# Key searches moved beside the score products, and memory's keys and values reordered

**Profile.** One profiled execution on the slowest core, in us unless ns is written; L12 is line 12 of the kernel. 1 busy time (PEld: TensorE's weight loads), 2 busy tenths in 40 slices (PEclk: granted clock), 3 DMA queues, 4 the chain that ended last, 5 costly groups with the idle time before them and its releaser, 6 DMA issues. The chain is left out here.

```text
span 3538.6 us, 53675 instructions
## 1 busy us (share of the span) xinstructions
PE 3268.6 (92%) x18869; PEld 2886.5 (82%) x18869; DVE 2359.9 (67%) x4070; ACT 974.3 (28%) x1683; POOL 1084.1 (31%) x752
## 2 busy tenths in 40 slices
PE   8879998796999999998999998979998998799989
PEld 6569997575999999998999997757886767578867
DVE  7566565647888988867888886476774324367741
ACT  2322222103333333333333333361120012312100
POOL 5111110341222222214433333304554432045544
PEclk9889999897999999999999999999999998699999
DMA  4000000223777777789999992103332320033323
GB/s 155 18 1 2 1 1 1 75 81 119 240 254 266 240 279 253 253 284 334 354 348 351 341 329 84 48 25 99 97 98 70 93 69 12 16 98 96 99 70 98
DMA packets 214327, 508.81 MB, mean 144 GB/s; under 512 B 18534, under 2 KB 102646, under 8 KB 210588
## 3 DMA queue, kind: packets, MB, share of 16 engines
q1 hardware_dynamic: 155420, 322.15, 27.0%
q0 software_dynamic: 36864, 134.23, 11.2%
q10 hardware_dynamic: 21888, 50.34, 3.7%
HBM read 454.21 MB, written 52.44 MB: 143 GB/s over the span
## 5 line engine op out<-in xcount | busy, mean ns | idle before, releaser
L177 PE MATMUL ev_acc<-ev_w_high,ev_high 128*128 128x384 f32 x1024 | 343.3, 335 | 9.2 <-DVE ev_w_low L2363 9.2
L178 PE MATMUL ev_acc<-ev_w_low,ev_high 128*128 128x384 f32 x1024 | 343.1, 335 | 0.0
L179 PE MATMUL ev_acc<-ev_w_high,ev_low 128*128 128x384 f32 x1024 | 343.0, 335 | 0.0
L177 PE MATMUL up_ps<-ffn_high,up_high 128*128 128x512 f32 x704 | 276.3, 392 | 5.8 <-DVEq L648 5.8
L2313 POOL DMA_INDIRECT ev_rows<-in_v,ev_list x128 | 178.2, 1392 | 328.9 <-DVE ev_row_sum L2368 316.7
L178 PE MATMUL up_ps<-ffn_low,up_high 128*128 128x512 f32 x704 | 275.1, 391 | 0.0
L179 PE MATMUL up_ps<-ffn_high,up_low 128*128 128x512 f32 x704 | 274.9, 391 | 0.0
L177 PE MATMUL eu_ps<-norm_unit_high,eu_high 128*128 128x384 f32 x768 | 265.6, 346 | 0.0
L172 POOL TENSOR_TENSOR up_low<-normed,up_high 128x1024 fp32r<-128x1024 f32 x88 | 211.3, 2401 | 177.1 <-DVE up_high L167 177.1
L179 PE MATMUL eu_ps<-norm_unit_high,eu_low 128*128 128x384 f32 x768 | 257.8, 336 | 0.0
L178 PE MATMUL eu_ps<-norm_unit_low,eu_high 128*128 128x384 f32 x768 | 257.5, 335 | 0.0
(11 more groups left out here) (602 smaller groups left out, 8397.8 us busy)
## 6 DMA issues: line engine op xcount, KB each, us to landing
normed<-in_u SPq DMA_DIRECT2D x128, 512.0 KB
mixed<-in_v SPq DMA_DIRECT2D x128, 512.0 KB, 6.5
normed<-in_w_up SPq DMA_DIRECT2D x88, 512.0 KB, 3.5
expert_act<-mixed ACTq DMA_DIRECT2D x128, 192.0 KB
expert_gates<-eu_gates ACTq DMA_DIRECT2D x24, 1024.0 KB, 6.6
expert_scores<-expert_gates SPq DMA_DIRECT2D x16, 1536.0 KB, 11.9
ev_act<-expert_act SPq DMA_DIRECT2D x128, 192.0 KB, 5.8
in_w_raw<-in_w_in SPq DMA_DIRECT2D x20, 512.0 KB, 3.5
```

The costliest lines, as they stand in the source:

```text
L177: nc.tensor.matmul(out, w_high.bitcast(F32R), x_high.bitcast(F32R), start=start, stop=False)
L178: nc.tensor.matmul(out, w_high.bitcast(F32R), x_low.bitcast(F32R), start=False, stop=False)
L179: return nc.tensor.matmul(out, w_low.bitcast(F32R), x_high.bitcast(F32R), start=False, stop=stop)
```

**Starting point.**

| what | us |
| --- | --- |
| median of three runs | 3555.51 |
| the profiled execution | 3540.71 |
| its span in the profile | 3538.6 |
| TensorE busy in the span | 3268.6 (92%) |
| VectorE busy in the span | 2359.9 (67%) |
| last score products begin | 798.90 |
| first search of the first block's rows begins (VectorE) | 803.17 |
| gates of the first block are written (VectorE) | 861.78 |
| first load of the first table is issued | 862.97 |
| first product with that table begins | 879.89 |

**Computes.**

```python
# experts, per token: 8 heads, two halves of 128 keys each, 16 kept
q = (xb @ wq).reshape(T, PEER_HEADS, 2, PEER_KHALF)
s = jnp.einsum('thpc,hpnc->thpn', q, keys)
v1, i1 = lax.top_k(s[:, :, 0], PEER_TOPK)
v2, i2 = lax.top_k(s[:, :, 1], PEER_TOPK)
cand = (v1[..., :, None] + v2[..., None, :]).reshape(T, PEER_HEADS, 256)
sc, pos = lax.top_k(cand, PEER_TOPK)
gate = softmax(sc)                       # idx: the keys' numbers at pos
act = gelu(einsum('td,thkd->thk', xb, u_tab[idx]))
out = einsum('thk,thkd->td', gate * act, v_tab[idx])

# memory (256 rows), for each of two layers
kv = rms_norm(mem, mem_norm_g) @ w_kv
k, v = jnp.split(kv, 2, axis=-1)
k = rms_norm(k, qk_norm_g[1])            # per head of 64
```

**Patch.**

- The first block's key searches of rows 0 to 13 are taken by VectorE inside `peer_scores`, two rows at a time, in every second tile from the fifth on and once after the last; rows 14 and 15 stay in the next stage.
- The memory is multiplied by its gain at once and goes into the products without its norm's root. Each key is multiplied by the root afterwards on GpSimd, ahead of the key's own norm; each value as it is copied out on ScalarE, by the root turned to one column per row. The order of TensorE's and ScalarE's work, and of the loads, is new.
- The first two tiles of the first expert table are loaded once the first layer's values are done, one stage earlier.

```diff
+                def best_keys(r):
+                    dve.wait_ge(kept, r + 2)
+                    topk.first_rows(dve, range(r, r + 2))
+
...
+                    if j >= 4 and j % 2 == 0:
+                        best_keys(j - 4)
+                best_keys(tiles - 4)
...
+        self.first_less = c.y[:, 8:10, :].rearrange("p a (r k) -> p (a r) k", k=KEYS)
...
+    def first_rows(self, dve, rows):
+
+        nc, best, where = self.nc, self.best, self.where
+        values = lambda r: self.scores[:, 0, r, :]
+        rest = lambda r: self.first_less[:, r % 8, :]
+        for r in rows:
+            ins = nc.vector.max(best[:, r, 0:8], values(r))
+        self.done(dve, ins)
+        for r in rows:
+            nc.vector.max_index(where[:, r, 0:8], best[:, r, 0:8], values(r))
+        for r in rows:
+            ins = nc.vector.match_replace(rest(r), best[:, r, 0:8], values(r), NEG)
+        self.done(dve, ins)
+        for r in rows:
+            ins = nc.vector.max(best[:, r, 8:16], rest(r))
+        self.done(dve, ins)
+        for r in rows:
+            ins = nc.vector.max_index(where[:, r, 8:16], best[:, r, 8:16], rest(r))
+        self.done(dve, ins)
+
+    FIRST_ROWS = 2 * HEADS - 2
...
+        if t:
+            self.two_rounds(dve, lambda r: self.scores[:, t, r, :], self.less, best, where, pause)
+        else:
+            self.first_rows(dve, range(self.FIRST_ROWS, 2 * HEADS))
         both = best[:, :, :].rearrange("p (h a) k -> p h a k", a=2)
...
                 for n in range(2):
-                    sp.dma_start(wk[n][:, :, :, :], a[f"w_mem_k{n}"].rearrange("j p k n -> p j k n")).then_inc(w_loaded[n], 16)
-                    sp.dma_start(wv[n][:, :, :], a[f"w_mem_v{n}"][0]).then_inc(w_loaded[n], 16)
+                    sp.dma_start(wk[n][:, :, :, :], a[f"w_mem_k{n}"].rearrange("j p k n -> p j k n")).then_inc(k_loaded[n], 16)
+                for n in range(2):
+                    sp.dma_start(wv[n][:, :, :], a[f"w_mem_v{n}"][0]).then_inc(v_loaded[n], 16)
+                sp.wait_ge(value_done, 1)
+                for b in range(2):
+                    table.load(sp, 0, b)
...
-                    pool_s.ends(nc.gpsimd.tensor_tensor(c.mem_k[n][:, :, :], c.mem_k[n][:, :, :], key_inv[n][:, :, :], ALU.mult), f"key{n}")
+                    pool.wait_ge(rooted, 1)
+                    pool.wait_ge(key_copied, n + 1)
+                    nc.gpsimd.tensor_tensor(c.mem_k[n][:, :, :], c.mem_k[n][:, :, :], inv[:, :].unsqueeze(1).to_broadcast([P, 2, MEM]),
+                                            ALU.mult).then_inc(key_rooted, 1)
+                    pool.wait_ge(key_raised, n + 1)
+                    nc.gpsimd.tensor_tensor(c.mem_k[n][:, :, :], c.mem_k[n][:, :, :], key_inv[n][:, :, :], ALU.mult).then_inc(key_normed, 1)
...
+                def scale(n):
+                    for k in range(DT):
+                        ins = nc.scalar.activation(scaled[n][:, k, :], mem[:, k, :], ACT.Copy, scale=col(c, f"mem{n}", k))
+                    ins.then_inc(scaled_made, 1)
+
+                def copy_key(n):
+                    act.wait_ge(key_done, n + 1)
+                    nc.scalar.activation(c.mem_k[n][:, :, :], ps_k[n][:, :, :], ACT.Copy).then_inc(key_copied, 1)
+
+                def square_key(n):
+                    act.wait_ge(key_rooted, n + 1)
+                    nc.scalar.activation(key_sq[n][:, :, :], c.mem_k[n][:, :, :], ACT.Square).then_inc(key_squared, 1)
+
+                def root_key(n):
+                    act.wait_ge(key_summed, n + 1)
+                    nc.scalar.activation(key_log[n][:, :, :], ps_len[:, :, :], ACT.Ln, scale=1.0 / HEAD, bias=eps[:, 0:1]).then_inc(key_logged, 1)
+                    act.wait_ge(key_logged, n + 1)
+                    nc.scalar.activation(key_inv[n][:, :, :], key_log[n][:, :, :], ACT.Exp, scale=-0.5).then_inc(key_raised, 1)
+
+                def gain_key(n):
+                    act.wait_ge(key_normed, n + 1)
+                    nc.scalar.activation(c.mem_k[n][:, :, :], c.mem_k[n][:, :, :], ACT.Copy, scale=col(c, f"mem_k{n}")).then_inc(key_kept, 1)
+
+                def keep_values(n):
+                    act.wait_ge(value_done, n + 1)
+                    for t in range(MT):
+                        ins = nc.scalar.activation(c.mem_v[n][:, t, :], ps_v[n][:, t, :], ACT.Copy, scale=inv_t[:, t:t + 1])
+                    ins.then_inc(value_kept, 1)
+
                 nc.scalar.preload_act_table_set("natural_log_exp_and_others")
                 for g in range(2):
                     act.wait_ge(h_turned, g + 1)
                     nc.scalar.activation(h_n[:, g * 512:(g + 1) * 512], ps_h[:, :, :].rearrange("p a b -> p (a b)"), ACT.Copy).then_inc(h_kept, 1)
                 act.wait_ge(mem_loaded, 16)
-                act_s.ends(nc.scalar.activation(sq[:, :, :], mem[:, :, :], ACT.Square), "sq")
-                pe_s.wait(act, 0, "sum")
-                pool_s.wait(act, 0, "eps")
-                act_s.ends(nc.scalar.activation(log[:, :], ps_sum[:, 0:MEM], ACT.Ln, scale=1.0 / D, bias=eps[:, 0:1]), "log")
-                act_s.wait(act, 0, "log")
-                act_s.ends(nc.scalar.activation(inv[:, :], log[:, :], ACT.Exp, scale=-0.5), "inv")
-                pool_s.wait(act, 0, "unit")
+                scale(0)
+                nc.scalar.activation(sq[:, :, :], mem[:, :, :], ACT.Square).then_inc(squared, 1)
+                scale(1)
+                act.wait_ge(summed, 1)
+                act.wait_ge(eps_set, 1)
+                nc.scalar.activation(log[:, :], ps_sum[:, 0:MEM], ACT.Ln, scale=1.0 / D, bias=eps[:, 0:1]).then_inc(logged, 1)
+                act.wait_ge(logged, 1)
+                nc.scalar.activation(inv[:, :], log[:, :], ACT.Exp, scale=-0.5).then_inc(rooted, 1)
+                copy_key(0)
+                act.wait_ge(root_turned, 1)
+                nc.scalar.activation(inv_t[:, :], ps_inv[:, :, 0], ACT.Copy).then_inc(root_kept, 1)
+                square_key(0)
+                copy_key(1)
+                root_key(0)
+                square_key(1)
+                gain_key(0)
+                root_key(1)
+                gain_key(1)
+                topk.raise_(act, 0)
+                act.wait_ge(root_kept, 1)
                 for n in range(2):
-                    for k in range(DT):
-                        ins = nc.scalar.activation(scaled[n][:, k, :], mem[:, k, :], ACT.Copy, scale=col(c, f"mem{n}", k))
-                    act_s.ends(ins, f"scaled{n}")
-                for n in range(2):
-                    pe_s.wait(act, 0, f"k{n}")
-                    act_s.ends(nc.scalar.activation(key_sq[n][:, :, :], ps_k[n][:, :, :], ACT.Square), f"key_sq{n}")
-                    act_s.ends(nc.scalar.activation(c.mem_k[n][:, :, :], ps_k[n][:, :, :], ACT.Copy), f"key{n}")
-                    pe_s.wait(act, 0, f"v{n}")
-                    act_s.ends(nc.scalar.activation(c.mem_v[n][:, :, :], ps_v[n][:, :, :], ACT.Copy), f"v{n}")
-                for n in range(2):
-                    pe_s.wait(act, 0, f"len{n}")
-                    act_s.ends(nc.scalar.activation(key_log[n][:, :, :], ps_len[n][:, :, :], ACT.Ln, scale=1.0 / HEAD, bias=eps[:, 0:1]), f"key_log{n}")
-                    act_s.wait(act, 0, f"key_log{n}")
-                    act_s.ends(nc.scalar.activation(key_inv[n][:, :, :], key_log[n][:, :, :], ACT.Exp, scale=-0.5), f"key_inv{n}")
-                for n in range(2):
-                    pool_s.wait(act, 0, f"key{n}")
-                    act_s.ends(nc.scalar.activation(c.mem_k[n][:, :, :], c.mem_k[n][:, :, :], ACT.Copy, scale=col(c, f"mem_k{n}")), f"gain{n}")
-                topk.raise_(act, 0)
+                    keep_values(n)
...
+                def key(n):
+                    pe.wait_ge(k_loaded[n], 16)
+                    pe.wait_ge(scaled_made, n + 1)
+                    for j in range(2):
+                        for k in range(DT):
+                            mm = nc.tensor.matmul(ps_k[n][:, j, :], wk[n][:, j, k, :], scaled[n][:, k, :], start=(k == 0), stop=(k == DT - 1))
+                    mm.then_inc(key_done, 1)
+
+                def length(n):
+                    pe.wait_ge(key_squared, n + 1)
+                    if n:
+                        pe.wait_ge(key_logged, n)
+                    nc.tensor.matmul(ps_len[:, :, :], c.ones64[:, :], key_sq[n][:, :, :], start=True, stop=True).then_inc(key_summed, 1)
+
+                def value(n, t):
+                    pe.wait_ge(v_loaded[n], 16)
+                    for k in range(DT):
+                        mm = nc.tensor.matmul(ps_v[n][:, t, :], scaled[n][:, k, t * P:(t + 1) * P], wv[n][:, k, :], start=(k == 0), stop=(k == DT - 1))
+                    return mm
+
                 for g in range(2):
                     if g:
                         pe.wait_ge(h_kept, g)
                     for k in range(4):
                         mm = nc.tensor.transpose(ps_h[:, k, :], c.h[:, 4 * g + k, 0:P], c.ident[:, :])
```

(110 more changed lines are left out.)

**Predicted.** A chain of stages with barriers, the first-choice stage set by VectorE's searches and memory's keys: 10 us off that stage, 3.5 us from the early table, less 2 us of late weights, about 12 us, giving 3542 us, between 3524 and 3551.

**After the run.** Faster: a run takes 0.61% less time than it did.

The changed kernel took 3529.06 us (median of four runs, 3526.64 to 3530.90), beside 3553.80 us for the kernel before: a ratio of 0.9939, 95% interval 0.9921 to 0.9956. A second set of runs of the same two kernels gave 3531.86 beside 3551.71 us, 0.9947, interval 0.9929 to 0.9965. By these ratios it is faster by 19 to 22 us, 0.5 to 0.6%; the medians themselves lie 24.7 and 19.9 us apart. The two profiled executions differ by less: spans of 3525.9 and 3538.6 us.

The account below looks back on a forecast made before the run.

Parts of the forecast that it names:

- Two chains end the stage, and VectorE's expert numbers come near 840 instead of 855 us.: Stage of the first choice: without the searches VectorE's numbers come near 840 us, not 855.3, so memory's chain decides alone.
- Memory's products start near 813 us and the stage ends near 852 instead of 862 us.: Same stage: without the root, memory's products start near 813 us, not 825.68; the stage ends 10 us earlier.
- The score products lose 2 us to late weights.: Score products, beside the moved searches: tiles that also carry the unit norm have less room; 2 us allowed as loss.
- The table's first tiles save 3.5 us.: Start of the next stage: first two tiles already loaded, saving 3.5 us between the load's issue and the first transposes.
- About 12 us, or 0.3%, survive, most likely within 0.5%.: Whole kernel: TensorE is full afterwards, so about 12 us should survive; within 0.5% 0.65, faster by over 0.5% 0.31.
- The time, 3542 us, between 3524 and 3551.: Whole kernel: predicted time of the changed kernel, 3542 us, with its range.
- The other way that was named: Score and memory products: searches delay high parts in every second tile by 2 us or more, early load delays memory: 3562 us.

**Why the prediction was right in its range and too small in its sum.**

The main cause of the shorter time is that the stage of the first choice had two chains of almost equal length, the searches on VectorE and memory's keys on the other engines, and both were shortened together. Counted from the first score product to the first product with the first expert table, the kernel before needs 190.0 us and the changed one 174.3. With only the searches put back it is 182.2 us, with only memory's old order put back 187.8, with only the early table load taken away 178.9. These losses of 7.9, 13.5 and 4.6 us make 26.0, more than the whole 15.7, as happens where two chains end side by side: shortening one alone uncovers the other. With memory's old order VectorE stood idle for 21.06 us behind its finished searches. Memory's change was put back only as a whole, so what the later root, the new order of work and the new order of loads gave each is not known.

- *Two chains end the stage, and VectorE's expert numbers come near 840 instead of 855 us.* Right: they came at 841.93 us.
- *Memory's products start near 813 us and the stage ends near 852 instead of 862 us.* Right: 813.28 us, and the next stage began at 851.83 us. Two things held the first product until then, the scaling that ended at 813.14 us and the first key's weights, for which the weight load waited to 813.25 us.
- *The score products lose 2 us to late weights.* Half of that: the last of them began at 799.3 instead of 798.2 us. TensorE's products waited 5.2 us for weights in both kernels, its weight loads 11.2 instead of 10.4 us. The stage of the first choice began 2.3 us later (805.09 instead of 802.76 us), the rest being the last pair of searches behind the last scores.
- *The table's first tiles save 3.5 us.* Undersized: 4.5 us between the stage's begin and the first product (17.0 to 12.5), and 4.6 by taking the early load away. The early transposes also ran at a higher clock (0.70 on average from the stage's begin to the first product, 0.50 before): eight took 1.07 us, 1.48 us after the last work, and 1.97 us in the kernel without the early load, where they waited 4.94 us for it.
- *About 12 us, or 0.3%, survive, most likely within 0.5%.* This is the step that failed: the sum, 10 + 3.5 - 2 = 11.5 us, was too small. The stage ended 11.1 us earlier (862.89 to 851.83 us) with the late weights already in it, where 10 - 2 = 8 had been reckoned, and the table gave 4.5: 15.6 us. Of the 3.1 us on the stage, 0.9 are a rounding (862 for 862.89), 0.9 the weights, and 1.3 small savings around it: the last pair of searches delayed its begin by less, its products began sooner behind its begin, and its end followed them sooner. On the half per cent the measurement is not decided: the ratios, 0.9939 and 0.9947, lie just beyond it, both intervals reach back within it (0.9956 and 0.9965), and 15.7 us are 0.44%.
- *The time, 3542 us, between 3524 and 3551.* The measured 3529 and 3532 us lie in the range, 10 to 13 us under the point. The range was wide enough for a sum that was 4 us short and for executions that differ by up to 16 us; that part is no merit of the sum.

The other way that was named, searches holding back the weights by two microseconds in every second tile and the early load delaying memory's products, didn't happen: the score products end 1.1 us later in all.

The 3 to 6 us by which the ratios exceed the 15.7 us are no gain of the changed stretch, which is the same within 0.2 us in two profiles of either kernel. Executions of one kernel differ by up to 16 us, and both kernels lose some 8 us in the last layer's attention in some executions, at a lower granted clock: from the first to the last up-projection product the two profiles of the kernel before took 967.3 and 975.2 us, those of the changed one 966.8 and 974.9. Profiles that are alike in this have spans 12.7 us (3538.6 and 3525.9) and 15.4 us apart (3546.3 and 3530.9, of which 1.8 us had been gained by the first score product already). They are less than 15.7 us apart because an earlier attention, outside the change, took 79.3 us in both profiles of the kernel before and 83.3 and 82.3 us in those of the changed one. What is left for the excess is how often each kernel has that loss, which the traces suggest and do not prove. In the runs made side by side, seven of eleven executions of the kernel before had the lower mean clock, 0.954 to 0.955, and three of six of the changed one had theirs, 0.956 to 0.957. Whether the change makes the loss rarer, or chance did, is not shown.

**What to carry to other kernels.**

Where a stage ends with two chains of nearly equal length, cost them both from the stage's begin before moving either: with the early table load beside it, the moved searches alone were worth 2.2 us here (190.0 to 187.8), memory's new order alone 7.8 (190.0 to 182.2), and both 15.7. Add up such a change between two marks that enclose it, and to a tenth of a microsecond: taking 862 for 862.89 us was a fifth of this sum's error. For effects under half a per cent compare marks inside the traces and take a second profile of both kernels: the spans, 12.7 us apart, mixed the 15.7 us of the change with 3 us lost elsewhere.

**What the runs showed of the hardware that was not expected.**

TensorE's granted clock was at its lower level through a stretch in which the engine was mostly busy: from 3000 to 3050 us of the kernel before, 44.38 of 50.00 us at 0.50 (1.2 GHz), in the many small products of an attention. Before it fell, the engine had been busy for 49.54 of 50.00 us at 1.00 (2900 to 2950 us), and then for 35.30 of 50.00. How early it fell there, 0.83 or 0.66 of full speed from 2950 to 3000 us, was different in two executions of the same program and the one at 0.66 came to the last up-projection product 7.8 us later.

GpSimd and VectorE held each other up. In the changed kernel these ran side by side:

```profile
827.04 2.29 DVE L1747 TENSOR_TENSOR mixed<-topk_part_f,topk_ranks 128x2048 f32<-128x2048 f32 x1
...
828.43 2.02 POOL L1837 TENSOR_TENSOR mem_k<-mem_k,mem_inv 128x512 f32<-128x512 f32 x1 [23.14 <-ACT mem_k L1858]
829.36 3.24 DVE L1750 TENSOR_TENSOR mixed<-mixed,topk_where_f 128x2048 f32<-128x2048 f32 x1
...
837.28 2.29 DVE L1750 TENSOR_TENSOR mixed<-mixed,topk_where_f 128x2048 f32<-128x2048 f32 x1
837.32 3.38 POOL L1840 TENSOR_TENSOR mem_k<-mem_k,mem_key_inv 128x512 f32<-128x512 f32 x1 [6.87 <-ACT mem_key_inv L1868]
839.61 2.29 DVE L1752 TENSOR_REDUCE topk_number<-mixed 128x128 f32<-128x2048 f32 x1
840.66 1.26 POOL L1837 TENSOR_TENSOR mem_k<-mem_k,mem_inv 128x512 f32<-128x512 f32 x1
...
845.23 1.27 POOL L1840 TENSOR_TENSOR mem_k<-mem_k,mem_key_inv 128x512 f32<-128x512 f32 x1 [3.30 <-ACT mem_key_inv L1868]
```

The product of 128x512 on GpSimd took 1.27 us at 845.23 us, with VectorE idle. Begun at 837.32 us beside VectorE's product it ended at 840.70 us, 1.13 us after VectorE's had ended at 839.57, as if it had run only then; the one of 828.43 us ended 1.12 us after VectorE's product of 827.04 in the same way. The other way round VectorE's product of 829.36 us, begun beside that one, grew from 2.29 to 3.24 us. The reduction at 839.61 us, with one input, kept its 2.29 us beside GpSimd, and GpSimd's product its 1.26. The Trainium skill, SBUF — State Buffer, section "SBUF: two separate sides", says that the port pair which the two engines share is an exclusive lock, held for a whole instruction by whichever starts first, a GpSimd operation that reads SBUF or a VectorE operation with two SBUF inputs; these rows agree. The delay cost little here: TensorE had the first layer's values to make meanwhile.
